# First stage of a hybrid encoder kernel: units convolved in pairs with taps in turn, longer rings, later key sums, stores issued from ScalarE

### Which function is being tuned?

```python
def reference(x, norm_w, w_in, ...):
    h = rmsnorm(x, norm_w[l])
    proj = jnp.einsum('bsd,de->bse', h, w_in[l])          # x: (1, 2048, 1024), w_in: (1024, 6176)
    ...
    qkv = proj[..., OFF_QKV:OFF_ZD]
    ...
    y_dn = deltanet_mixer(qkv, b_logit, a_logit, ...)
    y = jnp.einsum('bse,ed->bsd', jnp.concatenate([y_pool, y_dn], axis=-1), w_out[l])
    x = x + y
    return rmsnorm(x, final_norm_w)

def deltanet_mixer(qkv, ...):
    # depthwise convolution over time, 5 taps, centred, then SiLU
    qkv = lax.conv_general_dilated(qkv, conv_w..., padding=[(2, 2)], feature_group_count=c)
    qkv = jax.nn.silu(qkv)
    q, k, v = jnp.split(qkv, 3, axis=-1)
    ...  # l2norm of q and k per head of 128, gated delta rule forward and backward
```

### What does the change do?

It acts in the first stage alone. VectorE takes two units at once: tap 0 of the first, tap 0 of the second, tap 1 of the first, and so on, each step waiting for the step of the same unit two back in its list. ScalarE does SiLU and squares for a pair when it has evacuated the third unit behind the pair's first, and then issues both stores on its own queue, where SyncE's queue did it. Rings: rows 3 to 4, accumulators 4 to 5, key squares 2 to 3. TensorE sums key squares six units behind in place of three. To make room, the sums of squares of the norm take the place of a part of the second squares buffer (so ScalarE's second squares wait for the norm sum of the block before), and the root is taken in place; the wait for the scaling of the block before thus moves ahead of the logarithm.

```diff
--- before.py
+++ after.py
@@ -289,19 +289,20 @@
         NX = 3
         ring = [sb(f"x_raw{n}", [P, KT, BW]) for n in range(NX)]
         squares = [sb(f"squares{n}", [P, KT // 2, OW]) for n in range(2)]
-        ss = sb("ss", [P, 2, OW])
-        root, rstd, eps = sb("root", [P, OW]), sb("rstd", [P, OW]), sb("eps", [P, 1])
+        ss = squares[1][:, 0:2, :]
+        rstd, eps = sb("rstd", [P, OW]), sb("eps", [P, 1])
         w_gate = sb("w_gate", [P, KT, (NBS + 2) * 16])
-        NROW, NACC = 3, 4
+        NROW, NACC, NSQ = 4, 5, 3
+        SUMS_BEHIND = 6
+        assert N_FIRST % 2 == 0
         row = [sb(f"row{n}", [P, BW]) for n in range(NROW)]
         acc = [sb(f"acc{n}", [P, OWN]) for n in range(NACC)]
-        sq = [sb(f"sq{n}", [P, OWN]) for n in range(2)]
+        sq = [sb(f"sq{n}", [P, OWN]) for n in range(NSQ)]
         logits_t = sb("logits_t", [32, OW])
         rev_raw = sb("rev_raw", [P, CH, 16])
         logits_set, rev_ps = sem("logits_set"), sem("rev_ps")
         consts_in, vecs_in, gate_in, front_in = map(sem, ("consts_in", "vecs_in", "gate_in", "front_in"))
         x_in = [sem(f"x_in{n}") for n in range(NX)]
-        own_in = sem("own_in")
         x_sq, x_red, x_ps, x_root = map(sem, ("x_sq", "x_red", "x_ps", "x_root"))
         front_ht, front_hi = map(sem, ("front_ht", "front_hi"))
         x_ht, x_hi, x_ready, constants_set = map(sem, ("x_ht", "x_hi", "x_ready", "constants_set"))
@@ -328,6 +329,7 @@
             assert all(UNITS[u].block < r for u in rounds[r])
         rounds[NB] += range(at + MORE, N_FIRST)
         key_of = {u: i for i, u in enumerate(u for u in range(N_FIRST) if UNITS[u].kind == "k")}
+        taps_done = lambda u: (u // 2) * 2 * N_TAPS + 2 * N_TAPS - 1 + u % 2
         lead = lambda r: min(LEAD, len(rounds[r])) - 1
 
 
@@ -357,7 +359,7 @@
             def _(sp):
                 def load_x(b):
                     if b == OWN_B:
-                        sp.dma_start(sh.own_raw[:, :, :], a["x_own"]).then_inc(own_in, 16)
+                        sp.dma_start(sh.own_raw[:, :, :], a["x_own"]).then_inc(front_in, 16)
                         return
                     if b >= NX:
                         sp.wait_ge(x_ready, b - NX + 2)
@@ -367,10 +369,6 @@
                             sp.dma_start(ring[0][:, half, :], a["x_state"][0, :, half, :]).then_inc(done, 16)
                         return
                     sp.dma_start(ring[b % NX][:, :, :], a["x_state"][b, :, :, :]).then_inc(x_in[b % NX], 16)
-
-                def store(u):
-                    sp.wait_ge(silu_done, u + 1)
-                    sp.dma_start(unit_rows(sh, u), two_chunks(acc[u % NACC][:, :])).then_inc(stored[u % NACC], 16)
 
                 load_x(0)
                 sp.dma_start(sh.consts[:, :], a["consts"]).then_inc(consts_in, 16)
@@ -400,27 +398,25 @@
                         load_weight(sp, a, sh, 1)
                         load_weight(sp, a, sh, 2)
                     for u in units:
-                        if u >= 2:
-                            store(u - 2)
                         if LAST_UNIT[UNITS[u].tile] == u and u + 1 < N_FIRST:
                             load_weight(sp, a, sh, UNITS[u].tile + RING_FIRST + 1)
                 sp.wait_ge(gct_done, 2)
                 sp.dma_start(sh.gc_rows[0:P, :], gct[:, 0, :]).then_inc(gc_stored, 16)
                 sp.dma_start(sh.gc_rows[P:NSH, :], gct[0:NSH - P, 1, :]).then_inc(gc_stored, 16)
-                store(N_FIRST - 2)
-                store(N_FIRST - 1)
                 load_weight(sp, a, sh, N_TILES_FIRST + RING_FIRST)
                 for n in range(NACC):
-                    sp.wait_ge(stored[n], N_FIRST // NACC * 16)
+                    sp.wait_ge(stored[n], len(range(n, N_FIRST, NACC)) * 16)
                 sp.wait_ge(gc_stored, 32)
 
             @block.scalar
             def _(act):
                 def square(b):
                     if b:
-                        act.wait_ge(*((own_in, 16) if b == OWN_B else (x_in[b % NX], (b // NX + 1) * 16)))
+                        act.wait_ge(*((front_in, 32) if b == OWN_B else (x_in[b % NX], (b // NX + 1) * 16)))
                         act.wait_ge(x_red, 2 * b)
                     for half in range(2):
+                        if b and half:
+                            act.wait_ge(x_ps, b)
                         if b == 0:
                             act.wait_ge((front_in, x_in[0])[half], 16)
                         act.activation(squares[half][:, :, 0:width(b)], raw(b)[:, half * 4:half * 4 + 4, :],
@@ -430,12 +426,12 @@
 
                     act.wait_ge(x_ps, b + 1)
                     w = width(b)
-                    act.activation(root[:, 0:w], X_BANK[:, 0:w], ACT.Ln, bias=eps[:, :], scale=1.0 / D
+                    if b:
+                        act.wait_ge(x_ht, b)
+                    act.activation(rstd[:, 0:w], X_BANK[:, 0:w], ACT.Ln, bias=eps[:, :], scale=1.0 / D
                                    ).then_inc(x_root, 1)
                     act.wait_ge(x_root, 2 * b + 1)
-                    if b:
-                        act.wait_ge(x_ht, b)
-                    act.activation(rstd[:, 0:w], root[:, 0:w], ACT.Exp, scale=-0.5).then_inc(x_root, 1)
+                    act.activation(rstd[:, 0:w], rstd[:, 0:w], ACT.Exp, scale=-0.5).then_inc(x_root, 1)
 
                 def logits_out(b):
                     n = 32 if b == OWN_B else 16
@@ -457,7 +453,7 @@
                 def evacuate(u):
                     act.wait_ge(sh.unit_ps, u + 1)
                     if u >= NROW:
-                        act.wait_ge(sh.tap, (u - NROW + 1) * N_TAPS)
+                        act.wait_ge(sh.tap, taps_done(u - NROW))
                     act.activation(row[u % NROW][:, :], sh.ps[u % NPROJ][:, 0:BW], ACT.Copy)
                     if u >= NACC:
                         act.wait_ge(stored[u % NACC], u // NACC * 16)
@@ -466,13 +462,21 @@
                     centre_tap(act, sh, u, sh.ps[u % NPROJ], acc[u % NACC][:, :])
 
                 def silu(u):
-                    act.wait_ge(sh.tap, (u + 1) * N_TAPS)
+                    act.wait_ge(sh.tap, taps_done(u))
                     act.activation(acc[u % NACC][:, :], acc[u % NACC][:, :], ACT.Silu).then_inc(silu_done, 1)
                     if u in key_of:
                         act.wait_ge(silu_done, u + 1)
-                        if key_of[u] >= 2:
-                            act.wait_ge(sums_done, key_of[u] - 1)
-                        act.activation(sq[key_of[u] % 2][:, :], acc[u % NACC][:, :], ACT.Square).then_inc(sq_done, 1)
+                        if key_of[u] >= NSQ:
+                            act.wait_ge(sums_done, key_of[u] - NSQ + 1)
+                        act.activation(sq[key_of[u] % NSQ][:, :], acc[u % NACC][:, :], ACT.Square).then_inc(sq_done, 1)
+
+                def finish_pair(u0):
+
+                    silu(u0)
+                    silu(u0 + 1)
+                    for u in (u0, u0 + 1):
+                        act.wait_ge(silu_done, u + 1)
+                        act.dma_start(unit_rows(sh, u), two_chunks(acc[u % NACC][:, :])).then_inc(stored[u % NACC], 16)
 
                 def gate_exps():
                     act.wait_ge(v, N_MAG)
@@ -510,8 +514,8 @@
                         evacuate(u)
                         if LAST_UNIT[UNITS[u].tile] == u:
                             split_weight_high(act, sh, UNITS[u].tile + 2)
-                        if u:
-                            silu(u - 1)
+                        if u % 2 and u >= 3:
+                            finish_pair(u - 3)
                         if r < NBS and i == lead(r):
                             high(r)
                         if r == NB and i == EXP_AT:
@@ -520,7 +524,7 @@
                             gate_sum_exps()
                         if r == NB and i == ROOT_AT:
                             norm_root()
-                silu(N_FIRST - 1)
+                finish_pair(N_FIRST - 2)
 
             @block.gpsimd
             def _(pool):
@@ -586,7 +590,7 @@
                 def sums(key):
                     pe.wait_ge(sq_done, key + 1)
                     for c in range(CH):
-                        last = pe.matmul(SUM_BANK[:, key * CH + c:key * CH + c + 1], sq[key % 2][:, c * P:(c + 1) * P],
+                        last = pe.matmul(SUM_BANK[:, key * CH + c:key * CH + c + 1], sq[key % NSQ][:, c * P:(c + 1) * P],
                                          sh.const("ones")[:, 0:1], start=True, stop=True)
                     last.then_inc(sums_done, 1)
 
@@ -630,8 +634,8 @@
                         other_part(r)
                     for i, u in enumerate(units):
                         unit(u)
-                        if u - 3 in key_of:
-                            sums(key_of[u - 3])
+                        if u - SUMS_BEHIND in key_of:
+                            sums(key_of[u - SUMS_BEHIND])
                         if r < NB and i == lead(r):
                             other_part(r)
```

(17 more changed lines are left out.)

### Where does the old version spend its time?

The page is one execution under the profiler, slowest core; times in us unless marked ns, Lnnn a source line. Parts: engine busy times, 40 slices in busy tenths (PEclk is TensorE's granted clock), DMA queues, the critical chain, the costliest instruction groups (busy, mean ns, idle before and its releaser), DMA issues. The chain is left out here.

```text
span 1122.9 us, 21970 instructions; the slowest of 8 cores (1101.7 to 1122.9 us)
## 1 busy us (share of the span) xinstructions
PE 971.3 (86%) x8110; PEld 906.3 (81%) x8110; DVE 755.5 (67%) x1488; ACT 639.4 (57%) x1440; POOL 502.7 (45%) x713
## 2 busy tenths in 40 slices
PE   2799799979786998999999898988778988899887
PEld 1688688879785997988999897888778877889765
DVE  3889878789744577887777595687845453553584
ACT  4677677337454565666777576576535544434662
POOL 2344444111247543675366457445726656651010
PEclk9899989989977898999999998999979998899899
DMA  6644333222364455445653565565464465532562
GB/s 187 173 121 137 110 86 90 77 71 81 88 155 117 135 163 142 133 132 149 170 155 93 171 193 150 159 176 135 116 205 129 129 198 130 147 112 70 169 222 96
DMA packets 176138, 153.66 MB, mean 137 GB/s; under 512 B 56080, under 2 KB 143520, under 8 KB 175008
## 3 DMA queue, kind: packets, MB, share of 16 engines
q1 hardware_dynamic: 150128, 138.23, 43.3%
q10 hardware_dynamic: 25904, 14.03, 4.1%
HBM read 115.23 MB, written 36.99 MB: 136 GB/s over the span
## 5 line engine op out<-in xcount | busy, mean ns | idle before, releaser
L227 POOL TENSOR_TENSOR w_lo<-w_raw,w_hi 128x1024 fp32r<-128x1024 f32 x88 | 214.5, 2440 | 345.1 <-ACT w_hi L221 343.5
L268 DVE SCALAR_TENSOR_TENSOR be_acc<-own_raw,vecs_sb,be_acc 128x256 f32<-128x256 f32 x288 | 214.9, 750 | 31.4 <-ACT be_acc L256 23.6
L268 DVE SCALAR_TENSOR_TENSOR fi_acc<-fi_row,vecs_sb,fi_acc 128x256 f32<-128x256 f32 x256 | 177.8, 705 | 35.5 <-ACT fi_acc L256 28.4
L248 PE MATMUL bank<-fi_x_hi,w_hi 128*128 128x260 f32 x512 | 153.1, 299 | 3.7 <-POOL fi_x_lo L540 3.4
L248 PE MATMUL bank<-fi_x_hi,w_lo 128*128 128x260 f32 x512 | 148.7, 290 | 0.0
L248 PE MATMUL bank<-fi_x_lo,w_hi 128*128 128x260 f32 x512 | 148.6, 290 | 0.0
L248 PE MATMUL bank<-x_late_hi,w_hi 128*128 128x260 f32 x384 | 116.6, 304 | 18.9 <-POOL w_lo L227 10.5
L221 ACT ACTIVATE w_hi<-w_raw 128x1024 fp32r<-128x1024 f32 x88 | 93.7, 1064 | 53.2 <-DMA w_raw<-in_w_tiles 53.2
L248 PE MATMUL bank<-x_own_hi,w_hi 128*128 128x272 f32 (+1 forms) x384 | 115.8, 302 | 7.8 <-POOL w_lo L227 7.8
L248 PE MATMUL bank<-x_own_lo,w_hi 128*128 128x272 f32 (+1 forms) x384 | 115.6, 301 | 0.0
L248 PE MATMUL bank<-x_late_lo,w_hi 128*128 128x260 f32 x384 | 114.9, 299 | 0.0
(11 more groups left out here) (236 smaller groups left out, 2287.5 us busy)
## 6 DMA issues: line engine op xcount, KB each, us to landing
w_raw<-in_w_tiles SPq DMA_DIRECT2D x88, 512.0 KB, 4.3
sc_k<-kvq_rows SPq DMA_DIRECT2D x36, 256.0 KB, 4.3
sc_dmat<-gc_rows SPq DMA_DIRECT2D x36, 256.0 KB, 5.8
l_rows<-sc_lt SPq DMA_DIRECT2D x36, 256.0 KB, 5.3
sc_tm<-t_rows SPq DMA_DIRECT2D x36, 256.0 KB, 4.7
sc_v<-kvq_rows SPq DMA_DIRECT2D x36, 256.0 KB, 6.6
kvq_rows<-be_acc ACTq DMA_DIRECT2D x69, 128.0 KB, 3.4
kvq_rows<-fi_acc SPq DMA_DIRECT2D x64, 128.0 KB, 3.4
```

The costliest lines, as they stand in the source:

```text
L227: pool.tensor_tensor(sh.w_lo[weight_slot(t)][:, :, :], sh.w_raw[raw_slot(t)][:, :, :], sh.w_hi[weight_slot(t)][:, :, :].bitcast(F32), ALU. ...
L248: last = pe.matmul(bank[:, 0:width], w[:, k, :], v[:, k, part], start=(m == 0), stop=(m == 3 * KT - 1))
L268: dve.scalar_tensor_tensor(acc, row[:, at + tap:at + tap + OWN], sh.conv(x.block, tap, CONV_TILE[x.kind] + x.h), acc, ALU.mult, ALU.add).t ...
```

### How fast was the old version?

| what | value |
|---|---|
| time, median of 3 executions | 1125.26 us (1118.40 to 1137.17) |
| profiled execution: own time, span of slowest core (core 5) | 1124.73 us, 1122.9 us |
| spans of the eight cores | 1101.7 to 1122.9 us |
| mean granted TensorE clock, by core | 0.941 to 0.951 of full speed |
| TensorE matmul busy (share of the span) | 971.3 us (86%) |
| VectorE, ScalarE, GpSimd busy | 755.5 us (67%), 639.4 us (57%), 502.7 us (45%) |
| 256 convolution steps of VectorE in the first stage | 177.8 us busy, mean 705 ns |
| 64 stores of first-stage units, SyncE's queue, 128 KB each | median 3.4 us from issue to landing |

### What was predicted before the run?

TensorE was taken as nearly full in the first stage, so only its idle time could be won: 12.2 + 2 + 1 - 3, about 12 us, 10 or a little more at the end; 1114 us, 8 in 10 between 1102 and 1126.

### Did it help?

Change in run time: +1.9%.

| what | before | after |
|---|---|---|
| time, median | 1123.74 us | 1140.92 us (1139.88 to 1144.14) |
| ratio after / before | | 1.0188, 95% interval 1.0157 to 1.0219 |
| spans of the eight cores, profiled execution | 1101.7 to 1122.9 us | 1119.3 to 1138.3 us |
| mean granted TensorE clock, by core | 0.941 to 0.951 | 0.928 to 0.944 |
| TensorE, VectorE busy (slowest core: core 5, core 0) | 971.3, 755.5 us | 973.0, 711.3 us |

What follows compares the result with a forecast made beforehand.

Steps and rivals of the forecast that it cites:

- TensorE's 12.2 us of waits for squares: First stage: TensorE stands until ScalarE has squared a key unit; later sums, SiLU and squares should remove nearly all 12.2 us.
- starting a unit only with its partner and finishing it a pair later: First stage, cost of pairing: VectorE waits for the partner's evacuation, the round's last unit is convolved later; 3 us taken off.
- taps in turn: VectorE, first stage: independent steps at 0.41 us instead of 0.50 free an estimated 23 us; 2 us counted as gain.
- The wait for the gate's decay chain: First stage: this wait of 7.9 us stays, perhaps 1 us shorter as VectorE reaches the chain sooner.
- the store issues fall into ScalarE's idle time: First stage: ScalarE's 64 store issues were expected to fall into its idle time; no time was taken off for them.
- The prediction's way to slower: First stage: late stores make ScalarE wait for accumulators, TensorE's banks stay full; some 10 us lost, 1135 us.

### Why was the prediction wrong?

The prediction was 1114 us, a gain of about 1%; measured were 1140.92 us, 1.0188 of the kernel before.

The main cause is that two parts of the change delay one chain of work. In the first, taps that follow each other without a gap keep GpSimd waiting: the first low part of the weights in a round of six units took 6.3 to 6.5 us instead of 2.4 to 3.8. In the second, the sums of key squares stand six units behind with only three square buffers, so ScalarE waited for TensorE to finish the unit ahead (15.7 us in six waits, the longest 4.4). The chain that both delay is the high part of a weight by ScalarE, its low part by GpSimd, and the load of the next weight into the one raw buffer; TensorE's next matmuls hang on it, and TensorE waited 30.3 us for low parts where it had waited 1.8 (core 0).

With both undone, the taps done unit by unit and the sums five units behind, the changed kernel took 0.9968 of the kernel before (0.9934 to 1.0002), so the two hold the whole loss. With only the taps undone the ratio was 1.0102, with only the sums undone 1.0152, against 1.0188 with neither. The copy of the last unit of the first stage shows the parts more clearly (mean of the eight cores): 299.5 us in the kernel before, 322.0 as changed, 306.4 with the taps undone, 311.2 with the sums undone, 296.8 with both.

Step by step:

- The prediction took nearly all of TensorE's 12.2 us of waits for squares as a gain of the later sums. This step failed first. The waits did go, but they were hardly a gain to be had, since the next wait stood right behind them. In the kernel before, on core 0:

```profile
108.94 0.61 PE L589 MATMUL bank<-consts_sb,fi_sq 128*128 128x1 f32 x4 [1.92 <-ACT fi_sq L475]
110.50 0.39 PE L248 MATMUL bank<-fi_x_hi,w_hi 128*128 128x260 f32 x1 [0.96 <-POOL w_lo L227]
```

  TensorE waits 1.92 us for a square, runs the sum, and waits again for the low part that GpSimd ends at 110.45 us. Without the first wait it would have come to the second earlier and stood there longer. On core 5, from which the 12.2 us were read, the longest of the six waits is like that too:

```profile
138.56 2.60 POOL L227 TENSOR_TENSOR w_lo<-w_raw,w_hi 128x1024 fp32r<-128x1024 f32 x1 [8.55 <-ACT w_hi L221]
140.71 1.01 PE L589 MATMUL bank<-consts_sb,fi_sq 128*128 128x1 f32 x4 [5.89 <-ACT fi_sq L475]
```

  It ends at 140.71 us and the first low part of the round at 141.16. Four of the six waits there, 9.5 of the 12.2 us, lie at such a place, the sum behind them ending between 0.3 us ahead of the end of the low part and 0.6 us behind it; an estimate from the ends of the six waits and of these low parts puts the possible gain at 3 to 4 us. With sums five behind and taps unit by unit the waits for squares were back at 9.7 us on core 0, and the kernel was not slower for it.

- For starting a unit only with its partner and finishing it a pair later, the prediction took 3 us off and left the rest to the banks and to slack of ScalarE. That missed the ring of squares. The count goes like this: the second square of a pair, unit u, is made once unit u+2 has been evacuated, and its buffer was last used by unit u-3. Six behind, the sums of unit u-3 stand in TensorE's list after unit u+3, one unit too far. Five behind they stand after unit u+2, and the wait of 15.7 us is gone. In the stage this was worth 10.8 us beside taps in turn and 9.6 us beside taps unit by unit.

- The prediction expected taps in turn to free about 23 us of VectorE and counted 2 us of gain from that. The size was right: eight steps take 3.24 us instead of 4.01, and on core 0 VectorE is busy 711.3 us instead of 737.0, 26 us less. But its cost was put at nothing: that the pauses between VectorE's dependent steps let GpSimd in was not asked. With the changed order of taps and sums five behind, making each step wait for the one just before it brought the kernel from 1.0152 to 0.9985 of the kernel before (0.9938 to 1.0033). The waits alone are worth about 1.7% of the time there, and 10 us in the first stage.

- The wait for the gate's decay chain was to become perhaps 1 us shorter; it became 0.8 us longer, 8.7 us. That the store issues fall into ScalarE's idle time held: with the stores issued by SyncE's queue the kernel took 1.0197 of the kernel before, no better.

- The prediction's way to slower was that stores land too late for ScalarE. The kernel did become slower, by more than the 10 us named for this, but the cause was another. ScalarE waited 4.8 us for stores in all as changed, and 17.7 us in the kernel with both parts undone, which was no slower than the kernel before.

The hold-up itself: the Trainium skill, page "SBUF — State Buffer", section "SBUF: two separate sides", says that VectorE's instructions with two SBUF inputs and GpSimd's that read SBUF contend for a port pair which whoever starts first holds for the whole instruction. Where VectorE's steps have gaps, the durations here agree: its eight steps grow from 4.01 to 5.97 us beside a low part that keeps its 2.46 us. But at the start of a round in the changed kernel GpSimd was held up through nine instructions of VectorE, about 4 us, not through one. There, gaps between VectorE's instructions decide which of the two gives way; elsewhere in the same kernel a low part beside taps in turn took only 2.55 us, and what decides between these two cases is not shown.

What is left open: in the first stage the two parts nearly add up (15.6 and 10.8 us won back alone, 25.2 together), in the whole time they do not (0.9%, 0.4% and 2.2%). Behind the copy of the stage's last unit the profiled executions took 812.6 us in the kernel before, 807.1 as changed, 818.3 and 817.0 with one part undone, and 811.2 with both (means of the eight cores). These are single executions, and why they differ was not looked into.

### What carries over to other kernels?

Removing a wait is a gain only if the next thing that its engine needs is there by then: look at what the engine waits for right after it, and who makes that. Before an engine is packed tighter, ask who works in its gaps; here VectorE got 0.1 us faster per step and took 4 us per round from GpSimd, for which TensorE was waiting. Where the whole time is noisy, a fixed event at the end of the changed stage, read on all cores, shows more. When work is moved later in a ring, count every ring on its way, the small one (three squares) too, at the place in each engine's list where it is freed.

### What did the runs show of the hardware?

- At 128x256 fp32, eight steps of VectorE in two chains of four, each step waiting for the one before, take 4.01 us, 0.50 each; when each waits for the one two back, they take 3.24 us, 0.41 each. Each single step lasts 0.47 to 0.48 us in both; they start 0.52 us apart in a chain and 0.40 us apart in turn, so that in turn they overlap. The Trainium skill, page "VectorE: DVE Perf Modes", section "The DRAIN you can't avoid", gives the same time for eight copies with a semaphore after each and with one after the last only, and says that the semaphore costs nothing extra there. In the steps here, which are no copies, waiting for the last step and not for the one before it costs 0.1 us, and for these the measurement decides.
- At the start of a round, against taps that follow without a gap behind the scaling of a block, a GpSimd subtraction of 128x1024 that takes 2.4 us takes 6.0 to 6.5 us (all cores and rounds of the three kernels with such taps). Against taps with a gap of 0.04 us between them it takes 2.3 to 3.0 us, and VectorE's eight steps take 6.0 us instead of 4.0.
- Steps without a gap do not always hold GpSimd up: a low part that began within seven taps in turn took 2.55 us, and the seven taps took 5.01 us.
- Two store issues hold ScalarE's queue for 0.89 to 1.03 us; issuing the stores from SyncE instead brought the end of the first stage 1.5 us forward and did not show in the time of the kernel.
